# Token mixers on eight cores: step 8's gates and systems ahead of step 3, and the two transposes of solved blocks apart

## What was changed

On TensorE the products for step 8's gates go ahead of step 2's last level and state product of lane 1, and both gate-row products go directly behind that state product. ScalarE takes the exponentials and decays of step 8 ahead of, and between, the work for the inverse of step 3, packs step 8 earlier, and spreads lane 1 of step 3 later. VectorE forms step 8's sums and systems earlier and turns the blocks of group 2 earlier; turn_solved becomes two functions, called apart for groups 1, 2 and 3. No operation is added or removed.

```diff
--- before.py
+++ after.py
@@ -1653,16 +1653,15 @@
             key_products(0, 8)
             update_a(0, 2)
             level_t5(1, 2)
+            both(gates, 8)
             level_y5(1, 2)
             state_k(1, 2)
-            both(gates, 8)
+            both(gate_rows, 8)
             level_t4(0, 3)
             solve(1, 2)
             level_xy4(0, 3)
-            gate_rows(1, 8)
             update_a(1, 2)
             level_t5(0, 3)
-            gate_rows(0, 8)
             update_b(1, 8)
             level_t4(1, 3)
             level_y5(0, 3)
@@ -2047,22 +2046,23 @@
             pick_back(2)
             copy_t5(1, 2)
             copy_y5(1, 2)
-            both(spread, 3)
-            copy_t4(0, 3)
             exponentials(1, 8)
             exponentials(0, 8)
+            spread(0, 3)
+            decays(1, 8)
+            copy_t4(0, 3)
+            decays(0, 8)
             copy_y4(0, 3)
             copy_x4(0, 3)
-            decays(1, 8)
+            pack(1, 8)
+            spread(1, 3)
             copy_t5(0, 3)
+            copy_y5(0, 3)
             spread(0, 4)
-            copy_y5(0, 3)
-            decays(0, 8)
+            pack(0, 8)
             copy_t4(1, 3)
-            pack(1, 8)
             copy_x4(1, 3)
             copy_y4(1, 3)
-            pack(0, 8)
             copy_t5(1, 3)
             spread(1, 4)
             copy_y5(1, 3)
@@ -2280,7 +2280,7 @@
                     dve.wait_ge(solve_p, SOLVES * (g - 1))
                 dve.transpose(blocks[:, :, :], blocks_in[:, :, :].rearrange("p u c -> p c u")).then_inc(blocks_done, 1)
 
-            def turn_solved(g):
+            def turn_solved_rows(g):
 
                 if g:
                     dve.wait_ge(solve_p, SOLVES * g)
@@ -2291,6 +2291,8 @@
                     dve.wait_ge(masks_done, 1)
                     dve.wait_ge(late_full, 1)
                 dve.transpose(turned_rows[:, :, :].rearrange("p u a -> p a u"), solved[:, :, :]).then_inc(turned_done, 1)
+
+            def turn_solved_cols(g):
                 dve.transpose(turned_cols[:, :, :].rearrange("p u b -> p b u"), solved[:, :, :].rearrange("p a b -> p b a")).then_inc(turned_done, 1)
 
             def zero_inverse(m):
@@ -2419,7 +2421,8 @@
             few(7)
             sums(0, 5)
             few(3)
-            turn_solved(0)
+            turn_solved_rows(0)
+            turn_solved_cols(0)
             system(0, 5)
             decayed_k(0, 5)
             system(1, 5)
@@ -2458,23 +2461,24 @@
             residual(0, 2)
             system(0, 7)
             new_v(0, 2)
-            turn_solved(1)
+            states_b(7)
+            turn_solved_rows(1)
             new_state_a(0, 2)
-            states_b(7)
+            turn_solved_cols(1)
             residual(1, 2)
+            sums(1, 8)
+            sums(0, 8)
             new_v(1, 2)
-            sums(1, 8)
             decayed_k(1, 8)
+            system(1, 8)
             new_state_a(1, 2)
             turn_a(2)
-            sums(0, 8)
+            decayed_k(0, 8)
+            system(0, 8)
             residual(0, 3)
-            system(1, 8)
+            turn_blocks(2)
             new_v(0, 3)
-            system(0, 8)
-            decayed_k(0, 8)
             new_state_a(0, 3)
-            turn_blocks(2)
             residual(1, 3)
             states_b(8)
             new_v(1, 3)
@@ -2501,9 +2505,10 @@
             residual(0, 5)
             system(0, 10)
             new_v(0, 5)
+            turn_solved_rows(2)
+            new_state_a(0, 5)
+            turn_solved_cols(2)
             system(1, 10)
-            new_state_a(0, 5)
-            turn_solved(2)
             residual(1, 5)
             turn_blocks(3)
             new_v(1, 5)
@@ -2529,10 +2534,11 @@
             zero_inverse(9)
             new_state_a(1, 7)
             turn_a(7)
-            turn_solved(3)
             residual(0, 8)
+            turn_solved_rows(3)
+            new_v(0, 8)
+            turn_solved_cols(3)
             decayed_keys(0, 9)
-            new_v(0, 8)
             decayed_keys(1, 9)
             new_state_a(0, 8)
             residual(1, 8)
```

## What the kernel has to compute

```python
# per chunk of tokens, per head
lower  = where(strict, (k * beta) @ k.T * decay, 0)
system = lower + eye
sol    = triangular_solve(system, [v * beta, k * beta * exp(gc)])   # lower, unit diagonal
u, w   = sol[..., :dv], sol[..., dv:]
# the scan over chunks
v_new = u_n - w_n @ s
o_n   = (q * exp(gc)) @ s + (q @ k.T * decay) @ v_new
s     = s * exp(gc_last) + (k * exp(gc_last - gc)).T @ v_new
```

## The kernel as it stood

| What | Value |
| --- | --- |
| Median of 2 runs | 1061.58 us (1061.41 to 1061.76) |
| Profiled execution, its own time | 1061.22 us |
| Span of its slowest core | 1059.5 us |
| Spans of the 8 cores | 1054.8 to 1059.5 us |
| PE busy | 982.5 us (93%) |
| DVE busy | 659.3 us (62%) |
| ACT busy | 503.3 us (48%) |
| POOL busy | 300.4 us (28%) |

### Its profile

The page is one execution under the profiler, slowest core; times in us unless marked ns, Lnnn a source line. Parts: engine busy times, 40 slices in busy tenths (PEclk is TensorE's granted clock), DMA queues, the critical chain, the costliest instruction groups (busy, mean ns, idle before and its releaser), DMA issues. The chain is left out here.

```text
span 1059.5 us, 19222 instructions; the slowest of 8 cores (1054.8 to 1059.5 us)
## 1 busy us (share of the span) xinstructions
PE 982.5 (93%) x7350; PEld 869.5 (82%) x7350; DVE 659.3 (62%) x1356; ACT 503.3 (48%) x1094; POOL 300.4 (28%) x386
## 2 busy tenths in 40 slices
PE   3698999999999999999898989988999999999996
PEld 0396989989898998988777978977889489999995
DVE  1586576575766757435798767766575455555554
ACT  1535344352524535146636868675622344444442
POOL 0161415134140523204215834876520000000000
PEclk9998999999999999999999989999998999999998
DMA  8923434626153362538744534211173815556641
GB/s 281 339 97 79 171 94 151 192 73 200 55 195 116 134 203 63 214 120 282 213 128 127 170 117 117 61 44 58 41 219 96 262 40 179 179 179 181 185 132 41
DMA packets 56109, 154.41 MB, mean 146 GB/s; under 512 B 6705, under 2 KB 34129, under 8 KB 47698
## 3 DMA queue, kind: packets, MB, share of 16 engines
q1 hardware_dynamic: 56018, 153.18, 46.2%
HBM read 123.92 MB, written 29.25 MB: 145 GB/s over the span
## 5 line engine op out<-in xcount | busy, mean ns | idle before, releaser
L520 PE MATMUL acc<-h_hi_r,first_r 128*128 128x256 f32 x640 | 120.1, 288 | 6.5 <-DVE h_lo_r L809 6.0
L684 ACT ACTIVATE ytmp<-ytmp 128x512 f32<-128x512 f32 x38 | 24.0, 632 | 183.3 <-DVE ytmp L890 183.1
L520 PEld LDWEIGHTS acc<-h_hi_r,first_r 128*128 128x128 f32 x640 | 102.4, 195 | 6.9 <-DVE h_lo_r L809 6.1
L529 PE MATMUL acc<-w_hi_r,h_hi_r 128*128 128x512 f32 (+1 forms) x296 | 105.8, 358 | 0.0
L529 PE MATMUL acc<-w_hi_r,h_lo_r 128*128 128x512 f32 (+1 forms) x296 | 103.8, 351 | 0.0
L529 PE MATMUL acc<-w_lo_r,h_hi_r 128*128 128x512 f32 (+1 forms) x296 | 103.4, 349 | 0.0
L1041 POOL TENSOR_TENSOR sq<-ytmp 128x512 f32<-128x512 f32 x20 | 24.6, 1230 | 267.8 <-ACT ytmp L684 267.8
L2799 PE MATMUL ga<-h_hi,gu_hi 128*128 128x256 f32 x352 | 99.6, 283 | 0.7 <-DVE h_lo_r L2957 0.7
L2799 PE MATMUL ga<-h_hi,first_r 128*128 128x256 f32 x352 | 99.6, 283 | 0.0
L2799 PE MATMUL ga<-h_lo_r,gu_hi 128*128 128x256 f32 x352 | 99.6, 283 | 0.0
L520 PE MATMUL acc<-h_lo_r,first_r 128*128 128x256 f32 x320 | 91.5, 286 | 0.0
(11 more groups left out here) (392 smaller groups left out, 2566.6 us busy)
## 6 DMA issues: line engine op xcount, KB each, us to landing
records<-recb SPq DMA_DIRECT2D x9, 2832.0 KB, 16.5
first<-w_gate_up SPq DMA_DIRECT2D x22, 1024.0 KB, 7.4
mod_w<-w_mod_rest SPq DMA_DIRECT2D x128, 128.0 KB, 2.2
wd<-w_down SPq DMA_DIRECT2D x22, 512.0 KB, 4.8
w_lo<-w_piece SPq DMA_DIRECT2D x4, 2048.0 KB, 14.6
xt<-x_chain_t SPq DMA_DIRECT2D x7, 1024.0 KB, 8.6
rin_even<-records SPq DMA_DIRECT2D x12, 512.0 KB, 4.3
first<-records SPq DMA_DIRECT2D x22, 256.0 KB, 5.0
```

Source lines behind the costliest of these rows:

```text
L520: mm = pe.matmul(a[:, c * BT:(c + 1) * BT], w[:, k, at], h[:, k, :], start=k == 0 and n == 0, stop=k == KD - 1 and n == 2)
L529: mm = pe.matmul(a[:, 0:GROUP_COLS[g]], h[:, k, tok], w[:, k, :], start=k == 0 and n == 0, stop=k == KD - 1 and n == 2)
L684: act.activation(y, y, ACT.Silu).then_inc(silu_done, 1)
```

## Expected

The prediction took the kernel as bound by latency, in the chain of both lanes' states. Its terms, 3.4 + 2 - 1.4 - 1.5 = 2.5 us saved, gave 1059.0 us, range 1055.5 to 1062.0.

## Timing with the edit

The edit cost 0.80% of the run time.

| What | Before | With the change |
| --- | --- | --- |
| Median | 1061.74 us (10 runs) | 1070.27 us (11 runs) |
| Ratio to before | | 1.0080, 95% interval 1.0063 to 1.0097 |
| Profiled execution, its own time | 1061.22 us | 1067.73 us |
| Spans of the 8 cores | 1054.8 to 1059.5 us | 1058.0 to 1066.0 us |
| PE busy, slowest core | 982.5 us (93%) | 985.8 us (92%) |

The change costs 0.8% (0.63 to 0.97%), about 8.5 us. In some executions cores of one die run at a lower granted clock than the others and the time is longer: the ratios leave out those in which one die as a whole was longer, and from a trace that fell in one only stretches inside the mixers are read. Busy times hardly move, so the loss is waiting. The chain of the gated DeltaNet states shows where.

The account below looks back on a forecast made before the run.

Parts of the forecast that it names:

- Within 2%: Whole kernel: a time within 2% of before, either way, chance 0.98.
- the sign: Whole kernel: faster than before, by 2.5 us or 0.2%.
- the chain of states and its latency bound this stage: Where the change acts: bound by latency, both lanes' states being one chain that swaps between TensorE and VectorE.
- lane 1's state of step 2 comes 3.4 us sooner: Step 2, lane 1: with the gates earlier, solve 1.5 to 2.4 us sooner, update another 1 us, about 3.4 us.
- step 3 takes back 1.4 us for turn_blocks(2) and 1.5 us for catching on ScalarE and GpSimd: Step 3: turn_blocks(2) ahead of new_v(0, 3) costs up to 1.4 us; catching on ScalarE and GpSimd takes 1.5 us.
- lane 1 of step 3 brings 2 us: Step 3, second lane: a gain of 2 us in the sum.
- the blocks of group 2 turn 4 us sooner: VectorE, group 2: blocks turn some 4 us before 645.15, so GpSimd solves them before 687.11.
- GpSimd's solve of group 3 sets when step 9's inverses can be built: GpSimd, group 3: its end at 733.74 sets when step 9's inverses can be built, and the mixers' end.
- The way to the slower side: Step 8: group 3's column turn some 3 us later, update_a(0, 8) queued behind; without group 3's gain +3 us, 1064.6 us.
- GpSimd's gain: GpSimd, group 3: its solve starts 1 to 3 us sooner, as group 2 is solved sooner.

## Looking back

### Why the prediction was wrong

I forecast 1059.0 us (1055.5 to 1062.0), 2.5 us faster; measured were 1070.27 us, 0.8% slower (interval 0.63 to 0.97%). Within 2% was right, the sign was not.

The states of the two lanes form one chain through the steps: state product (state_k), residual, solve, new_v, update (update_a) and new state, on TensorE and VectorE in turn. TensorE's list also holds the products that build the inverses of coming steps (level_t4 is the first of them), and these wait for ScalarE's copies of the solved blocks (spread), which wait for VectorE's row and column turns. Times of states are counted from lane 1's new state of step 1, times above 600 us from the start of the trace.

The main cause is that the change put work which the chain of states does not need soon ahead of work that TensorE's list waits for, in two places. At step 3, ScalarE's work for step 8, decays(0, 8), pack(1, 8) and pack(0, 8), stands ahead of the copies for the inverses of steps 3 and 4: TensorE idles 2.74 us in level_t4(1, 3) and state_k(0, 3) starts 3.9 us late (core 4), and lane 0's state takes 5.5 us more (9.4 to 14.9 us, core 5). With these three and lane 0's work for step 8 on VectorE put back, turn_blocks(2) and the turns of group 2 put back too and group 3's turned together, that state came 3.7 us sooner (38.4 to 34.7 us, core 5; 36.2 to 36.4 us on three cores whose clock fell there) and the kernel took 1.0019 (1.0001 to 1.0037) of the time before. How much of the 3.7 us is ScalarE's part and how much VectorE's was not tried, and the 2.1 us left against before (32.6 us) stay open. At step 8, the column turn of group 3 behind new_v(0, 8) holds spread(0, 9), and with it level_t4(0, 9), ahead of update_a(0, 8): TensorE idles 5.23 us (0.48 before). The kernel before with this one edit took 1.0036 (1.0019 to 1.0052) of its time, 3.9 us more; with it taken out of the change the chain ended 4.8 us sooner.

Point by point:

- That the chain of states and its latency bound this stage: right. Engines' busy times moved by less than 4 us, the chain from step 1 to step 9 by 8.9 us on core 5, and the time by 8.5 us.
- That lane 1's state of step 2 comes 3.4 us sooner: this failed as a forecast of the kernel. It was read on core 0, and there 4.3 us came (27.8 to 23.5 us). But core 0 had run largely at half clock there (granted clock 0.68 from 624 to 636 us), and from lane 0's to lane 1's state of step 2 it took 13.6 us against 10.4 on core 4, at 1.00. Core 4 had 1.36 us of idle ahead of v_dec (lane 1's new_v on VectorE) where core 0 had 5.10, and on such cores the state went from 23.2 to 23.5 us. I took one core's low clock for a wait that the order makes.
- That step 3 takes back 1.4 us for turn_blocks(2) and 1.5 us for catching on ScalarE and GpSimd: a term of the sum that was mis-sized. The mechanism was named (spread(1, 3) and pack(1, 8) ahead of copy_t5(0, 3)), but in place of 2.9 us it cost 5.5 us. decays(0, 8), level_t4(1, 3) ahead of state_k(0, 3) in TensorE's list, and the half clock behind the idle time were left out. turn_blocks(2) ahead of new_v(0, 3), priced at up to 1.4 us, cost some 0.2 us on core 4, where the solve ran at the half clock: new_v started at 644.01 and the solve had ended at 643.77 (641.69 + 2.08).
- That lane 1 of step 3 brings 2 us: it brought none. From lane 0's to lane 1's state it took 10.7 us with the change and 10.7 before (core 5).
- That the blocks of group 2 turn 4 us sooner: on core 0, from 37.0 to 33.0 us, as forecast; on core 4 it went from 32.5 to 32.9, so nothing was won. The chain ahead of it on core 4 had no low clock to get rid of.
- That GpSimd's solve of group 3 sets when step 9's inverses can be built: wrong. VectorE's row turn had waited 0.46 us for it; with the change it waited not at all, and it was the place of the column turn in VectorE's list that set it (ScalarE waited 5.93 us for that turn).
- The way to the slower side, by the column turn of group 3, update_a(0, 8) behind level_t4(0, 9), at +3 us: that is what happened, at 4.4 us on core 5. The sum held nothing for it, and this is the step that, with the 3.4 us that did not come and the 5.5 us of step 3, turned the sign. I kept it out of the sum because I took GpSimd's gain for its counterweight. A wait ending in TensorE's own list deserved a term of the sum, not a sentence beside it.
- No term held the price of a turn placed ahead of the chain: in the kernel before with only the row and column turns of groups 1, 2 and 3 apart, VectorE idled 4.41 us for GpSimd with lane 0's state of step 5 queued behind, and the kernel took 1.0076 (1.0059 to 1.0093) of the time before. In the change this did not show, because its chain was already late.

On the order of the list: with the change a product whose data were ready did not pass one ahead of it that waited (update_a(0, 8) had v_dec from 741.71, and ran at 747.02 behind level_t4(0, 9) at 746.22). The Trainium skill, page "TensorE: Matmul & The Clock Gate", section "Part 3: Packing small matmuls — row/col tiling", calls matmuls a strict FIFO, without reordering. With that the traces agree.

On the clock: four products of 128 x 128 took 1.16 us where the granted clock was 1.00, and 2.08 us behind idle times of 2.74 and 5.23 us; over 636 to 650 us the granted clock was 0.66 on core 4, before it was 1.00. That is 0.92 us for each link of the chain on TensorE until it recovers, 1.7 us at lane 0's state of step 3 in the kernel with lane 0's work for step 8 put back, where cores with one list ran it at the two clock levels. The Trainium skill's page "TensorE: Matmul & The Clock Gate", in "Part 1: The HAM clock gate", describes two levels, 1.2 and 2.4 GHz, chosen by how busy the engine has been; these 1.16 and 2.08 us fit that.

### What to carry to other kernels

When independent work is moved forward in one engine's list, list what stands behind it there and who waits for that, engine by engine; the price is paid where an in-order list waits, here on TensorE, and not where the work was put. A transpose or a pack that "fits into a wait" is only free if its consumer isn't ahead of the chain in another list. Before a wait is priced, compare the same lines on several cores: a core at the low clock shows waits that the order doesn't make, and the gain from removing them is not there on the others.

### What the runs showed of the hardware that was not expected

- In the kernel with lane 0's work for step 8 put back, the same lists with the same idle time of 1.95 us went on at full clock on one core (solve 1.16 us) and at half on another (2.08 us), in one execution, 1.7 us apart at the next state. Cores of one kernel also lie apart: in the kernel before the chain from step 1 to step 9 took 156.3 us on core 5 and 161.1 us on core 0, and 3.2 us of this came between two states of step 2, where core 0's granted clock was 0.68.
- 22 calls of a float32 product of 128 columns with 64 output rows took 4.97 us at full clock and appear as 44 instructions, 113 ns each.
- A gain and a loss at two places of a chain need not add: the turns apart cost about 8 us alone and the whole change about 8.5 us, though step 3 is undisturbed in the first and loses 5.5 us in the second.
